# Mixture of experts: the list of places is made on chip, and the table in memory and the overflow counts move among the first experts

### What is the reference?

```python
def hierarchical_moe(h, wg, bg, we, be, w_gate, w_up, w_down):
    g_prob = jax.nn.softmax((ht @ wg + bg).astype(jnp.float32), axis=-1)
    g_p, g_idx = lax.top_k(g_prob, 1)
    e_logits = (ht @ we + be).astype(jnp.float32).reshape(t, N_EXPERT_GROUPS, EXPERTS_PER_GROUP)
    e_in = e_logits[jnp.arange(t), g_idx[:, 0]]
    e_p, e_loc = lax.top_k(jax.nn.softmax(e_in, axis=-1), TOP_K)
    gates = g_p * e_p / jnp.sum(e_p, axis=-1, keepdims=True)
    expert = g_idx * EXPERTS_PER_GROUP + e_loc
    ...
    def expert_block(args):
        xb, e = args
        hid = jax.nn.silu(xb @ w_gate[e]) * (xb @ w_up[e])
        return hid @ w_down[e]
    ...
    y = jnp.zeros((t, d), h.dtype).at[tok_s].add(yb[dest] * g_s[:, None].astype(h.dtype))
```

### What was edited?

For each of the two choices of a token, VectorE makes a one-hot of its position in its expert's list (`POH`, 128 wide, per tile of 128 tokens) and a one-hot of the expert's rank times the token, the row of the result and the gate (`VAL`, 32 x 3). TensorE multiplies and sums them over the 16 pairs of tile and choice, which gives `IX` in PSUM; a product with a shifting matrix folds the small experts' 64 places to both halves of the partitions. The table in memory is still written, by 16 indirect transfers, four in each of steps 0 to 3 of the experts; it is read by the overflow phase alone. Which expert stands where is worked out at the start of VectorE's program for the experts, the table's rows in step 0, and the overflow counts in steps 2 to 5; the running sum of 31 additions is now a masked product and a sum.

```diff
+    e.late = dict(RANK=new(NE), M3=new(NE, NE), T3=new(NE, NE), COUNT=new(NE), RK=new(2, NT), PO=new(2, NT), g1=new(NT), g2=new(NT),
+                  CR=new(NE), CNT=new(NE), NO=new(NE), CO=new(NE), LINE=new(NE), TO=new(NE, MAX_OVER + 1), OL=new(4, MAX_OVER + 1),
+                  TX=new(MAX_OVER + 1, NE), S1=new(NT))
...
+    IOTA, SHIFT, TOKI, TOK = new(P), new(P), new(2, NT), new(2, NT)
+    VAL = [new(NT, NE, 3) for k in range(2)]
+    POH = [[new(P) for t in range(NT)] for k in range(2)]
+    IXF, HALF = new(NE, 3), new(2)
+    IX = e.IX = A(AT_HT + 2 * D, NE, 4)
...
+            sp.dma_start(SHIFT, e.d.shift).then_inc(S.shift_ld, 16)
...
-            g.wait_ge(S.row_ready, 1)
-            for k in range(2):
-                for t in range(NT):
-                    g.indirect_dma_start(out=e.d.tab, out_offset=bass.IndirectOffsetOnAxis(ap=sloti[:, k, t:t + 1], axis=0),
-                                         in_=rowi[:, k, t, :], in_offset=None).then_inc(S.tab_st, 16)
-            g.wait_ge(S.tab_st, 16 * 2 * NT)
...
+                    pe.wait_ge(S.oh_ready, k * NT + t + 1)
+                    ins = pe.matmul(PIX.rearrange("p x c -> p (x c)"), POH[k][t], VAL[k][:, t, :, :].rearrange("p x c -> p (x c)"), start=k + t == 0, stop=k * NT + t == 2 * NT - 1)
+            ins.then_inc(S.ix_psum, 1)
+            pe.wait_ge(S.shift_ld, 16)
+            pe.wait_ge(S.ix_ready, 1)
+            pe.matmul(PSH.rearrange("p x c -> p (x c)"), SHIFT, IXF[:, N_BIG:, :].rearrange("p x c -> p (x c)"), start=True, stop=True).then_inc(S.sh_psum, 1)
...
+            v.wait_ge(S.iota_done, 1)
+            v.tensor_copy(IOTA, IOTA.bitcast(I32))
+            v.tensor_copy(TOK, TOKI.bitcast(I32))
+            v.drain()
+            v.tensor_scalar(TOK[:, 1, :], TOK[:, 1, :], float(SEQ - SKIP), None, ALU.add)
+            v.drain()
 
             v.wait_ge(S.cnt_psum, 1)
+            v.tensor_copy(COUNT, PN)
             v.scalar_tensor_tensor(KEY, PN, float(NE), e.rowp("sort_e", NE), ALU.mult, ALU.add)
             v.drain()
             op(M3, row3(KEY, NE, NE), over3(KEY, NE, NE), ALU.is_gt)
             red(RANK, M3, ALU.add)
             pos = PG.rearrange("p (t n) -> p t n", n=NE)
-            v.scalar_tensor_tensor(EL, row3(RANK, NT, NE), float(TS), pos, ALU.mult, ALU.add)
+            for k, oh in enumerate((OH1, OH2)):
+                op(T, oh, row3(RANK, NT, NE), ALU.mult)
+                red(RK[:, k, :], T, ALU.add)
+                op(T, oh, pos, ALU.mult)
+                red(PO[:, k, :], T, ALU.add)
+            for k, g in enumerate((g1, g2)):
+                op(T, over(RK[:, k, :], NE), row3(e.rowp("iota_e", NE), NT, NE), ALU.is_equal)
+                v.tensor_tensor(VAL[k][:, :, :, 0], T, over(TOK[:, 0, :], NE), ALU.mult)
+                v.tensor_tensor(VAL[k][:, :, :, 1], T, over(TOK[:, 1, :], NE), ALU.mult)
+                v.tensor_tensor(VAL[k][:, :, :, 2], T, over(g, NE), ALU.mult)
+                if k == 0:
+                    v.drain()
+                    v.tensor_scalar(TOK[:, 1, :], TOK[:, 1, :], float(SEQ), None, ALU.add)
+                for t in range(NT):
+                    v.tensor_scalar(POH[k][t], IOTA, PO[:, k, t:t + 1], None, ALU.is_equal).then_inc(S.oh_ready, 1)
+                v.drain()
+            v.wait_ge(S.ix_psum, 1)
+            v.tensor_copy(IXF, PIX).then_inc(S.ix_ready, 1)
+            ixi = IX.bitcast(I32)
             v.drain()
-            v.wait_ge(S.iota_done, 1)
-            for k, (oh, g) in enumerate(((OH1, g1), (OH2, g2))):
-                op(T, oh, EL, ALU.mult)
-                red(s1, T, ALU.add)
-                v.tensor_copy(sloti[:, k, :], s1)
-                v.tensor_copy(ROW[:, k, :, 2:3].rearrange("p t o -> p (t o)"), g)
-                v.drain()
-            v.sem_inc(S.row_ready, 1)
-
-
-            op(M3, row3(RANK, NE, NE), over3(e.rowp("iota_e", NE), NE, NE), ALU.is_equal)
-            op(T3, M3, row3(e.rowp("iota_e", NE), NE, NE), ALU.mult)
-            red(PERM, T3, ALU.add)
-            v.tensor_copy(e.PERM, PERM)
-            op(T3, M3, row3(PN, NE, NE), ALU.mult)
-            red(CR, T3, ALU.add)
...
+            v.tensor_scalar(ixi[:, 0:N_BIG, 0], IXF[:, 0:N_BIG, 0], float(SEQ), None, ALU.add)
+            v.tensor_scalar(ixi[:, 0:N_BIG, 1], IXF[:, 0:N_BIG, 1], float(SKIP), None, ALU.add)
+            v.tensor_copy(IX[:, 0:N_BIG, 2], IXF[:, 0:N_BIG, 2])
+
+            v.wait_ge(S.sh_psum, 1)
+            v.tensor_scalar(ixi[:, N_BIG:, 0], PSH[:, :, 0], 2.0, HALF[:, 0:1], ALU.mult, ALU.add)
+            v.tensor_scalar(ixi[:, N_BIG:, 1], PSH[:, :, 1], 2.0, HALF[:, 1:2], ALU.mult, ALU.add)
+            v.tensor_copy(IX[:, N_BIG:, 2], PSH[:, :, 2])
...
+            sp.wait_ge(S.line_ready, 1)
...
-            tab = e.d.tab.rearrange("(x r) c -> r x c", r=TS)
-            g.dma_start(IXI[:, 0:N_BIG], tab[0:P, 0:N_BIG]).then_inc(S.ix_ld, 16)
-            for h in (0, 1):
-                g.dma_start(IXI[h * SMALL:(h + 1) * SMALL, N_BIG:], tab[0:SMALL, N_BIG:]).then_inc(S.ix_ld, 16)
-            g.wait_ge(S.ix_ld, 48)
+            def table(n):
+                k, t = n // NT, n % NT
+                g.indirect_dma_start(out=e.d.tab, out_offset=bass.IndirectOffsetOnAxis(ap=e.sloti[:, k, t:t + 1], axis=0),
+                                     in_=e.rowi[:, k, t, :], in_offset=None).then_inc(S.tab_st, 16)
+
             gather(0)
             gather(1)
-            g.wait_ge(S.ix_ready, 1)
             for x in range(NE):
                 if x + 2 < NE:
                     gather(x + 2)
+                if x == 0:
+                    g.wait_ge(S.row_ready, 1)
+                for n in range(4 * x, min(4 * x + 4, 2 * NT)):
+                    table(n)
...
-            v.wait_ge(S.ix_ld, 48)
-            v.tensor_scalar(IXI[:, N_BIG:, 0:2], IXI[:, N_BIG:, 0:2], 2.0, e.pcol("half", 1), ALU.mult, ALU.add).then_inc(S.ix_ready, 1)
...
+            def who_stands_where():
+                op(M3, row3(L["RANK"], NE, NE), over3(iota, NE, NE), ALU.is_equal)
+                op(T3, M3, row3(iota, NE, NE), ALU.mult)
+                red(LINE, T3, ALU.add)
+                v.tensor_copy(e.PERM, LINE).then_inc(S.line_ready, 1)
+
+            def table_rows():
+                for k, g in enumerate((L["g1"], L["g2"])):
+                    v.scalar_tensor_tensor(L["S1"], L["RK"][:, k, :], float(TS), L["PO"][:, k, :], ALU.mult, ALU.add)
+                    v.drain()
+                    v.tensor_copy(e.sloti[:, k, :], L["S1"])
+                    ins = v.tensor_copy(e.rowi.bitcast(F32)[:, k, :, 2:3].rearrange("p t o -> p (t o)"), g)
+                    v.drain()
+                v.sem_inc(S.row_ready, 1)
+
+
+            def blocks_over():
+                op(T3, M3, row3(L["COUNT"], NE, NE), ALU.mult)
+                red(CR, T3, ALU.add)
+                op(CR, CR, e.rowp("cap_e", NE), ALU.subtract)
+                v.tensor_scalar(NO, CR, 0.0, None, ALU.is_gt)
+                v.drain()
+                for b in range(1, MAX_BLOCKS):
+                    v.tensor_scalar(L["CNT"], CR, float(P * b), None, ALU.is_gt)
+                    v.drain()
+                    op(NO, NO, L["CNT"], ALU.add)
+
+            def blocks_up_to():
+                op(T3, row3(iota, NE, NE), over3(iota, NE, NE), ALU.is_le)
+                op(T3, T3, row3(NO, NE, NE), ALU.mult)
+                red(CO, T3, ALU.add)
+                v.tensor_copy(OV.bitcast(I32)[:, 2, 0:1], CO[:, NE - 1:NE])
+                v.drain()
+
+
+            def block_places():
+                v.tensor_copy(N, OL.bitcast(I32)[:, 0, :])
+                v.drain()
+                op(TO, over3(CO, NE, nb), row3(N, NE, nb), ALU.is_le)
+                red(X, TO.rearrange("p x n -> p n x"), ALU.add)
+                op(TO, TO, over3(NO, NE, nb), ALU.mult)
+                red(B, TO.rearrange("p x n -> p n x"), ALU.add)
+                op(N, N, B, ALU.subtract)
+                v.tensor_scalar(X, X, float(NE - 1), None, ALU.min)
+                v.drain()
+
+            def block_rows():
+                v.tensor_scalar(N, N, float(P), float(SMALL), ALU.mult, ALU.add)
+                v.tensor_scalar(B, X, N_BIG - 0.5, float(P - SMALL), ALU.is_lt, ALU.mult)
+                v.drain()
+                op(N, N, B, ALU.add)
+                v.scalar_tensor_tensor(N, X, float(TS), N, ALU.mult, ALU.add)
+                v.drain()
+                v.tensor_scalar(N, N, float(NE * TS - P), None, ALU.min)
+                op(TX, over3(X, nb, NE), row3(iota, nb, NE), ALU.is_equal)
+                op(TX, TX, row3(LINE, nb, NE), ALU.mult)
+                red(X, TX, ALU.add)
+                v.tensor_copy(OV.bitcast(I32)[:, 0, :], X)
+                v.tensor_copy(OV.bitcast(I32)[:, 1, :], N)
+                v.drain()
+
+            who_stands_where()
             tokens_out(0)
             for x in range(NE):
                 p = x % 2
                 if x + 1 < NE:
                     tokens_out(x + 1)
```

(87 more changed lines are left out.)

### What did one profiled run look like?

How to read it: one execution, slowest core, us unless ns; L and a number is a source line. 1 busy time by engine, 2 the same in 40 slices (tenths; PEclk the granted TensorE clock), 3 DMA queues, 4 the chain that set the end, 5 groups by cost and what they waited for, 6 DMA issues and landing times. The chain is left out here.

```text
span 1985.5 us, 16315 instructions
## 1 busy us (share of the span) xinstructions
PE 1771.2 (89%) x5928; PEld 882.3 (44%) x5928; DVE 621.6 (31%) x982; ACT 294.2 (15%) x562; POOL 100.9 (5%) x117
## 2 busy tenths in 40 slices
PE   8999999899988888999799999850999999999990
PEld 4555444334455555444356555530444444444430
DVE  1232058944446664000233334325000000000003
ACT  2221000011321354000111111100011111111110
POOL 1000000000000000000000000004011111111110
PEclk9999999899989899999899999975999999999995
DMA  5010111001031400300200000024599999999966
GB/s 201 22 44 0 43 42 34 30 32 43 11 127 43 160 32 26 126 21 21 85 11 11 11 11 12 21 90 196 220 405 424 420 421 415 420 414 414 410 248 255
DMA packets 44454, 296.44 MB, mean 149 GB/s; under 512 B 5611, under 2 KB 6075, under 8 KB 31714
## 3 DMA queue, kind: packets, MB, share of 16 engines
q1 hardware_dynamic: 33266, 261.72, 32.9%
q0 software_dynamic: 9968, 29.62, 3.9%
q10 hardware_dynamic: 1152, 4.19, 0.5%
HBM read 276.01 MB, written 23.70 MB: 151 GB/s over the span
## 5 line engine op out<-in xcount | busy, mean ns | idle before, releaser
L1809 PE MATMUL psum<-arena 128*128 128x512 f32 (+1 forms) x1024 | 338.5, 597 | 1.3 <-DVE arena L1865 1.3
L406 PE MATMUL psum<-arena 128*128 128x512 f32 x704 | 310.6, 604 | 15.2 <-ACT arena L443 12.3
L1285 PE MATMUL psum<-arena 128*128 128x512 f32 x512 | 226.7, 597 | 2.4 <-DVE arena L1366 1.3
L406 PEld LDWEIGHTS psum<-arena 128*128 128x128 f32 x704 | 136.1, 194 | 188.0 <-issue 171.0
L1809 PEld LDWEIGHTS psum<-arena 128*128 128x128 f32 (+1 forms) x1024 | 132.3, 164 | 184.8 <-issue 183.1
L260 PE MATMUL psum<-arena 128*128 128x512 f32 x384 | 168.2, 597 | 1.3 <-DVE arena L296 1.3
L1141 PE MATMUL psum<-arena 128*128 128x512 f32 x384 | 165.0, 592 | 1.6 <-DVEq L104 1.6
L495 DVE SCALAR_TENSOR_TENSOR arena<-arena (+1 forms) x117 | 150.3, 1284 | 17.5 <-issue 13.5
L1285 PEld LDWEIGHTS psum<-arena 128*128 128x128 f32 x512 | 96.3, 192 | 112.7 <-issue 107.5
L1141 PEld LDWEIGHTS psum<-arena 128*128 128x128 f32 x384 | 72.9, 190 | 93.1 <-issue 93.1
L260 PEld LDWEIGHTS psum<-arena 128*128 128x128 f32 x384 | 72.6, 191 | 91.4 <-issue 89.7
(11 more groups left out here) (233 smaller groups left out, 1466.1 us busy)
## 6 DMA issues: line engine op xcount, KB each, us to landing
arena<-w_gu SPq DMA_DIRECT2D x64, 2048.0 KB, 11.4
arena<-w_down SPq DMA_DIRECT2D x32, 2048.0 KB, 11.3
arena<-w_feat SPq DMA_DIRECT2D x22, 512.0 KB, 3.2
arena<-x SPq DMA_DIRECT2D x16, 512.0 KB, 3.5
arena<-ca_wkv SPq DMA_DIRECT2D x8, 1024.0 KB, 7.4
arena<-yc SPq DMA_DIRECT2D x8, 1024.0 KB, 15.0
arena<-w_out SPq DMA_DIRECT2D x1, 6144.0 KB, 17.9
arena<-ca_wq POOLq DMA_DIRECT2D x2, 2048.0 KB, 15.1
```

The source lines that it names most:

```text
L406: ins = pe.matmul(e.PS[:, 2 * j + h, :], W[j][:, k, :], HT[:, k, 512 * h:512 * h + 512], start=k == 0, stop=k == KD - 1)
L1285: ins = pe.matmul(out[:, 512 * h:512 * h + 512], src[:, k, :], w[h][:, k, :], start=k == 0, stop=k == KD - 1)
L1809: ins = pe.matmul(out, XT[p][:, k, 0:tokens_], WGU[p][:, k, c * EH:(c + 1) * EH], start=k == 0, stop=k == KD - 1)
```

### How fast was the old version?

| | |
|---|---|
| time, median of 3 runs | 1989.13 us (1988.83 to 1990.2) |
| profiled execution, its time and its span | 1987.25 us, 1985.5 us |
| TensorE busy, whole span | 1771.2 us (89%) |
| 1320 to 1340 us: TensorE busy, share of the DMA engines | 4.72 us, 0.55 |
| 1340 to 1366 us: TensorE busy, granted clock, share of the DMA engines | 2.77 us, 0.50, 0.80 |
| 1366 to 1392 us: TensorE busy, granted clock, share of the DMA engines | 1.97 us, 0.50, 0.16 |
| 1442 to 1942 us: TensorE busy, granted clock, share of the DMA engines | 489.89 us, 1.00, 0.95 |
| VectorE, count of blocks over (from L1546 to the last of L1626 and L1546) | 1355.31 to 1362.74 us |
| VectorE, running sum over the experts (L1629 and 31 additions) | 1362.74 to 1370.21 us |
| VectorE, place of each block (from L1635) | 1370.21 to 1375.19 us |
| VectorE, row of each block (from L1646) | 1375.19 to 1378.80 us |
| step 2: hidden transposes (L1818), first start | 1448.84 us |
| the 16 writes of the table (L1522), first to last issue | 1351.52 to 1372.62 us |

### What did the forecast say?

Before the first transposes TensorE waits on one chain of VectorE, table and gather; behind it TensorE bounds the kernel, 489.89 of 500 us busy. 1989.1 - 17 + 7.5 gave about 1979.5 us, range 1974 to 1985.

### Faster or slower?

Faster: a run takes 0.58% less time than it did.

The changed kernel takes 1977.01 us, the median of 4 runs (1976.43 to 1977.77), against 1988.98 us for the kernel before on the same chip: a ratio of 0.9942, 95% interval 0.993 to 0.9954. It is 12.0 us faster. The profiled execution took 1976.47 us with a span of 1974.8 us.

A forecast was written before the change was run, and what follows sets the result against it.

The forecast's parts named there:

- The chain: VectorE, table and gather, from the end of cross attention to the first transposes at 1389.23 us: forecast 17 us shorter.
- the 16 products of one-hot positions: End of routing, on TensorE at half clock: 0.6 us each for 96 columns, 10 us in all.
- VectorE's second half: End of routing: VectorE's work for the second half, forecast to hide under the 16 products on TensorE.
- The copy, the shift product and the small operations: End of routing, behind the 16 products: copy, shift product and six small operations, 2.5 us.
- VectorE's inserted work: Experts' first steps, between the tokens' evacuation and the product the hidden transposes need: about 7.5 us given back together.
- Step 4: Fifth of the experts' steps, counted from 0: its 5.0 us of VectorE work fit, so nothing is lost.
- The strongest way to the other side: Experts' first steps: 2048 16-byte packets delay gathers and scatters, kernel near 1992 us; slower by over 0.2% given 0.04.
- the net: Whole kernel: 17 us off the chain, about 7.5 us given back, from 1989.1 to about 1979.5 us.

### Why was the prediction right, and where its terms missed?

The cause of the gain, shown: between the routing and the experts nothing overlaps, and the change takes 21.1 us out of that chain, from 61.43 us between the last logits and TensorE's first transposes to 40.30. Of these, 16.5 us are VectorE's routing, which ends that much sooner; 5.0 us are the barrier and the read of the table; the gather itself took 0.4 us more. Then 8.9 us were given back among the first steps (1.50 up to the hidden transposes of step 0, 7.38 from there to step 5) and 1.1 us at the very end; from step 5 to the last one it took what it took before (427.38 us against 427.41). The kernel went from 1988.98 us to 1977.01.

- **The gain needs both parts of the change.** The forecast treated the end of routing as one chain and took both off together. That was right. Before the change VectorE's counts ended at 1378.80 us. The last of the table's 16 writes, 1.27 us from issue to issue, was issued at 1371.65 us (1372.62 is where that issue ends). With the 3.9 us from last issue to open barrier that the kernel with the counts moved alone shows, the table was done near 1375.6 us, an estimate: only some 3 us sooner than the counts. With the counts moved alone the chain to the first transposes was 4.4 us shorter, steps 0 to 5 took 7.4 us more, and the kernel took 1991.05 us, 0.1% slower than before. That loss is VectorE's order, the same as in the changed kernel; with the counts issued behind the products this half alone would be some 4 us faster than before, an estimate from these stretches that no run here shows. With the list made on chip but the counts left in routing, 23.5 us of counting still stood ahead of the gather, the chain was 2.1 us longer than before, and the kernel took 1993.18 us. Each half leaves the other as the wait that ends last.
- **The chain was forecast 17 us shorter and was 21.** The direction and the mechanism held; the term that was mis-sized most was the 16 products of one-hot positions. They were estimated at 0.6 us each, 10 us in all, from the durations of lone products, and took 0.41 us each, 6.6 us in all, one behind the other without a gap; VectorE's second half hid under them as forecast, and then waited 2.0 us for the last of them. The copy, the shift product and the small operations behind them were put at 2.5 us and took 1.35 (1361.38 to 1362.73). VectorE's routing so ended at 1362.7 us and not at 1366.5.
- **VectorE's inserted work stalls TensorE: right, and the main cost.** It stands between the evacuation of the next tokens and the product that the hidden transposes read. Forecast 1.2, 2.5, 2.2, 0 and 1.5 us for steps 0, 2, 3, 4 and 5; measured 1.5, 1.9, 2.2, 1.7 and 1.6 us. In step 0 the wait itself grew by the 1.2 us that were forecast (from 2.00 to 3.18); the other 0.3 us are in the first gate and up product (16.92 us against 16.60), and stayed when VectorE's work was issued behind its products. In step 2 the forecast's own figures, 7.4 us of work in a slack of 5.1, give 2.3 us and not 2.5. With all of that work issued right behind the product instead, steps 0 to 5 took 88.40 us as before the change, and the kernel took 1968.03 us: a ratio to the kernel before of 0.9893.
- **Step 4 was forecast free, and lost 1.7 us; this step failed.** Its VectorE work did fit. But behind the wait of 2.1 us in step 3 TensorE's granted clock fell from 1.00 to 0.50, that is from 2.4 to 1.2 GHz, and the product of step 4 took 8.78 us instead of 7.09. With only the sum of step 3 issued behind its product (one run), wait and half clock were both gone and the steps took 3.84 us less. The Trainium skill, page "TensorE: Matmul & The Clock Gate", Part 1, says that the gate which follows TensorE's activity takes only these two levels, and that throttled is the default which activity releases; the trace agrees, with 0.50 as its lowest stretch and 1.00 around it. Why the clock fell behind this wait, and stayed at 1.00 behind the longer one of step 0, stays open.
- **The end of the kernel: not forecast.** From the last hidden transposes to the end of the span it took 57.7 us before and 58.8 after. The whole of it lies between the end of the last scatter's issue and the first load of the final phase (14.66 us, then 15.79). It was 57.8 us with the counts moved alone, and 58.7 to 59.3 us in the three other kernels that make the list on chip. What it hangs on stays open.
- **The strongest way to the other side did not come.** It had the table's 2048 small writes, beside weight loads at a DMA share of 0.95, delay gathers and scatters by 4 us in each of four steps. TensorE waited for a gather once, the first, and with all the writes in place but VectorE's work issued behind the products steps 0 to 5 were as fast as before, at 88.40 us. The gathers have room: the one issued at 1417.75 us was used at 1445.55.

So the net was forecast at 9.5 us, and the two profiled spans differ by 10.7: the gain was taken 4.1 us too small and the loss 2.5 us too small (7.5 forecast, 8.9 and 1.1 measured), and routing began 0.5 us later in the trace of the changed kernel. The two misses partly cancelled, so that the forecast total lies closer than its two parts; that much of it is luck. The medians, 12.0 us apart, lie 1.3 us beyond what these two executions show.

### What carries over to other kernels?

Where two chains run side by side to a barrier, take the length of both before valuing a change to one: here one half alone took 4.4 us off the way to the experts, the other half alone added 2.1, and both together took off 21. Small work that is moved under a busy engine should be issued behind the operation which that engine waits for next, not ahead of it; that order alone was worth 9 us here. In the sum for such a stall, allow for the clock as well as for the wait.

### What was not expected of the hardware?

A short wait of TensorE can cost its clock too, and the length of the wait does not tell. In the changed kernel the clock fell behind a wait of 2.1 us (step 3), and not behind waits of 3.2, 1.7 and 1.6 us (steps 0, 2 and 5). With the list made on chip but the counts left in routing it fell behind the 3.2 us of step 0, and the steps took 1.69 us more for it. With the counts moved alone it fell behind the 2.1 us of step 3 once more, with the same 8.78 us for the next product. The Trainium skill, page "TensorE: Matmul & The Clock Gate", Part 1, says that the monitor's window is free-running, so that the moment of a change depends on where in it the work lands. A fall behind one wait of 3.2 us and none behind another fits that, but no run here shifted the waits in time to show it.

The read of the table cost far more than its size: 64 KB in three loads (32, 16 and 16 KB) held the gather back 5.2 us from the issue of the first load (1379.60 to 1384.80). The Trainium skill, page "DMA: Bandwidth & Descriptors", section "Anatomy of one DMA", says that the fixed cost of a transfer is mostly the wait for its completion to be confirmed. The trace agrees only in part. The loads moved little and landed late (4.1 us after its issue the first, 3.2 us the others in the median), but GpSimd spent 2.9 us on the three issues (1379.60 to 1382.48), no packet moved in the first 1.6 us, and only some 0.9 us lie between the last packets, near 1383.6 us, and the first instruction that waited for them (1384.57). So here most of the 5.2 us stood ahead of the last packet.
